# Early modulation with stationary weights, x loaded sooner, one bias for two streams, half a late chunk to TensorE, in a two-layer diffusion backbone

## The chip, the cores and the metric

The kernel is one program on one NeuronCore of a Trainium2 chip (trn2). The metric is the device time of one execution in microseconds (us); smaller is better. The engines are named as the profile names them: PE is TensorE (matmuls), PEld its weight loads, DVE is VectorE, ACT is ScalarE, POOL is GpSimd, SP is SyncE, which here only issues DMAs. Everything is computed in float32.

## The reference, cut to what matters

Two layers of a backbone over 512 latent and 256 context tokens, 1024 channels. Layer 0 mixes tokens with a 2-D Fourier transform and a linear map, layer 1 with differential attention; each is followed by a retrieval channel mixer that gathers 16 experts for each of 8 heads and each token. The change touches layer 0 alone, and there the vectors that modulate it:

```python
mod_l = (jax.nn.silu(c) @ w_mod[i] + b_mod[i])[:, None, :]          # latent stream
mod_c = (jax.nn.silu(c_ctx) @ w_mod[i] + b_mod[i])[None, None, :]    # context stream
sh1_l, sc1_l, ga1_l, sh2_l, sc2_l, ga2_l = jnp.split(mod_l, 6, axis=-1)
sh1_c, sc1_c, ga1_c, sh2_c, sc2_c, ga2_c = jnp.split(mod_c, 6, axis=-1)
hl = modulate(rmsnorm(xl, norm_g[i, 0]), sh1_l, sc1_l)
hc = modulate(rmsnorm(xc, norm_g[i, 0]), sh1_c, sc1_c)
yc, yl = fourier_mixer(hc, hl, four_w_out[j], ctx_out)
xl = xl + ga1_l * yl
hl = modulate(rmsnorm(xl, norm_g[i, 1]), sh2_l, sc2_l)
...
tokens = jnp.concatenate([hl.reshape(B * L, D), hc.reshape(B * C, D)], axis=0)
out = peer_ffn(tokens, peer_wq[i], peer_keys[i], peer_u[i], peer_v[i])
```

`w_mod[0]` is 1024 x 6144. The kernel cuts its columns into 12 chunks of 512: chunks 0 to 3 (shift 1 and scale 1) are the early ones, needed before the Fourier transform; chunks 4 to 11 are the late ones.

## The kernel before

All data live in one SBUF tensor, `arena`, and one PSUM tensor, `ps`, of eight banks of 512 floats. Places in `arena` are numbers at the head of the file, and buffers are reused by hand. Each engine has its own instruction stream, written out by hand in the order in which it runs; engines meet at semaphores, and a wait holds everything behind it on that engine.

**Early modulation.** `silu_c` holds silu(c) and silu(c_ctx) as 8 blocks of 128 rows x 2 columns. SP loads the four early chunks (`weights_in`, 2 MB each, as 8 blocks of 128 x 512) and the tokens x (`tiles_in`, 1 MB for two tiles of 128 tokens). On PE, `product(ch)` holds the two columns of `silu_c` stationary and moves 512 columns of weights, 8 matmuls to a 2 x 512 row pair (L669). ACT copies the row pair out of PSUM (`f_row`, L485), and `columns(ch)` (L677) turns it with matmuls of two moving columns into 128 x 2 columns in bank 3, four to a chunk. Of chunk 3, PE does only the first half of the depth; DVE sums the second half elementwise (`f_part`, L575 and L577), and PE reduces that over the partitions and adds it (L683). From bank 3, DVE makes shift and scale (`f_coef`, L587 to L596). A matmul instruction in float32 leaves two records on PE in the trace and two weight loads on PEld; every count behind an x in the timelines is of such records.

**Fourier transform.** `token_transform(g)` for eight groups (L692, L700) reads the normalised tokens; `channel_transform(g)` (L713 to L720) reads what ACT scaled with `f_coef` (L505 to L512). `fourier_out(i)` (L760, L775, L776) makes the seven items of the linear map.

**Late modulation.** DVE sums chunks elementwise over the depth: `late_sum(q)` takes half a chunk, 8 instructions of 128 x 512 (L267, L269). `late_spread(j)` on PE (L319) sums it over partitions into all of them, by a matmul with ones, and `late_out(j)` on DVE (L330) adds the bias, which POOL has loaded for each stream (`late_tables`, L243). One late chunk, `PE_CHUNK` 4, is done on PE instead (`late_product`, L769), copied by ACT as a row pair (L534) and spread by L316. `late_spread` 5 writes banks that `late_out` 3 must have read (the tuple in `late_spread`).

**After the opening.** The first tokens are normalised (L1677, L1685), turned (L1696) and scored (L1548, L1555, L1566), DVE picks experts (L1590 to L1656), and POOL gathers their rows, 1 MB to a gather (L2039, 768 in layer 0), into a ring of eight slots. The slots lie where the linear map's weights lay, so gathers 2 and 3 wait for 5 items of it and gather 4 for all 7. DVE takes the dot products (L1920) and PE sums the rows (L1839). Layer 1 follows the end of layer 0 and repeats the retrieval with 512 gathers.

Of the kernel before, what the change touches and what calls it, by code (L numbers as in the profile page):

```python
# [47 lines left out]
F_ROW_AT = 13312  # L48
# [10 lines left out]
F_LATE_ROW_AT = 28392  # L59
F_PLUS_AT = 28904  # L60
F_SP64_AT = 29416
F_LATE_W_AT = (29672, 31720, 18152, 34536)
# [13 lines left out]
F_PART_AT = 54224  # L76
# [52 lines left out]
def build(nc, x, cc, w_mod0, w_early1, w_late1, b_mod, norm_g, cols, four_w, diff_w_in, diff_lam, diff_g, diff_w_out, peer_wq,  # L129
# [35 lines left out]
    pick = pers[:, 96:100]  # L165
# [23 lines left out]
    SUMMED = [j for j in range(LATE) if j != PE_CHUNK]  # L189

# [20 lines left out]
    def late_buffer(q):  # L211

        return q % 3 if q < 2 * (LATE - 3) else q % 2 if q < 2 * (LATE - 2) else 3
# [7 lines left out]
    def late_buffer_free(i, q):  # L221

        if i == 0:
            return max([v + 1 for v in range(q) if late_buffer(v) == late_buffer(q)], default=0)
        return q - 1 if q >= 2 * (IN_STEPS + 2) else q - 3

    def late_acc(i, j, s):
        return at((F_LATE_ACC_AT[2 if j == 5 else j % 2] if i == 0 else LATE_A1_AT + 512 * (j % 2)) + 512 * s, 512)
# [26 lines left out]
    def late_sum(dve, i, q):  # L255
# [5 lines left out]
        if q % 2 == 0 and (i or j != 5):  # L261
            wait(dve, n + "spread", j - 1)
# [12 lines left out]
        if q % 2:  # L275
            last.then_inc(sem(n + "sum"), 1)
# [30 lines left out]
    def late_spread(pe, i, j):  # L307
        n = f"m{i}_late_"
        if i == 0 and j == PE_CHUNK:
            pe.wait_ge(sem("m0_late_row"), 1)  # L310
# [3 lines left out]
        for s in range(late_streams(i)):  # L314
            if i == 0 and j == PE_CHUNK:
                last = nc.tensor.matmul(late_bank(i, j, s), f_ident[0:2, s:s + 1].to_broadcast([2, P]), f_late_row,  # L316
                                        start=True, stop=True)
            else:
                last = nc.tensor.matmul(late_bank(i, j, s), late_ones(i), late_acc(i, j, s), start=True, stop=True)  # L319
        last.then_inc(sem(n + "spread"), 1)  # L320

    def late_out(dve, i, j):
# [3 lines left out]
        if j == 0:  # L326
            dve.wait_ge(sem(n + "bias"), 16 * (1 + 4 * late_streams(i)))
# [24 lines left out]
    f_late_row = at(F_LATE_ROW_AT, 512)[0:2, :]  # L352
# [7 lines left out]

    def f_weights(ch):
        return at(F_WMOD_AT + 4096 * ch, KD, 512)

    def f_row(ch):
        return at(F_ROW_AT + 512 * ch, 512)[0:2, :]

    def f_part(s):

        return at(F_PART_AT + 512 * s, 512)

# [52 lines left out]
    def fourier_sp(sp):  # L423
# [26 lines left out]
        late_load(sp, 0, 3, 2 * (LATE - 3))  # L450

    def fourier_pool(pool):
# [19 lines left out]
    def fourier_act(act):  # L472
# [3 lines left out]
        for lo, hi in ((0, LT), (LT, NT)):  # L476
# [54 lines left out]
    def late_row_out(act):  # L531

        act.wait_ge(sem("m0_late_product"), 1)
        nc.scalar.copy(f_late_row, bank(4)[0:2, :]).then_inc(sem("m0_late_row"), 1)  # L534

    def fourier_dve(dve):
# [3 lines left out]
        nc.vector.memset(pick, 0.0)  # L540
        dve.drain()
        nc.vector.memset(pick[:, 0:1], 1.0)
        nc.vector.memset(pick[:, 3:4], 1.0)
# [26 lines left out]
        dve.wait_ge(sem(f"mod_w{EARLY - 1}"), 16)  # L570
        for k in range(KD // 2, KD):
            for s in range(2):
                a, w, c = f_part(s), f_weights(EARLY - 1)[:, k, :], silu_c[:, k, s:s + 1]
# [1726 lines left out]
```

## Time and profile before

| | before |
|---|---|
| median of 3 runs | 3805.61 us (3804.53 to 3806.03) |
| profiled execution, its own time | 3802.85 us |
| its span | 3801.1 us |
| PE busy | 3287.8 us (86%) |
| DVE busy | 2754.6 us (72%) |
| ACT busy | 1635.6 us (43%) |
| POOL busy | 1502.1 us (40%) |
| software DMA queue, the gathers among it | 1378.99 MB, 88.3% of 16 DMA engines |

Busy shares are means over the whole span, whose stages have different limits. The opening, up to the steady gathering at about 175 us, is under 5% of it, and its own limits are read from its timelines. A timeline lists each engine's instructions in order of time, neighbours of one line merged, with the idle time before and what ended it in brackets. The trace's clock column shows what clock TensorE was granted: 1.00 is 2.4 GHz and 0.50 is 1.2 GHz. The records of that column begin some microseconds after PE's first matmul, and the column reads 1.00 where there is no record.

### The profile page before, as it was taken

The numbers are of one execution on the slowest core, as the hardware profiler recorded it, in microseconds if no ns is written. First come the engines' busy times: TensorE is split into PE (matmuls) and PEld (weight loads), VectorE is DVE, ScalarE is ACT, GpSimd is POOL, SyncE is SP. The second block draws the span as 40 slices with busy tenths as digits, with TensorE's granted clock in tenths as the row PEclk, the third lists the DMA queues.
The fourth block names the chain that finished last, engine by engine and source line by source line (L and its number), as shares of the span: only waits on it lengthen the run. The fifth ranks groups of instructions, "written<-read, shape, count | busy, mean of one in ns | idle before, by whom it ended". The sixth has DMA issues, their size and how long they took to land. (4 is left out here: it accounts for less than half of the span.)

```text
span 3801.1 us, 37144 instructions
## 1 busy us (share of the span) xinstructions
PE 3287.8 (86%) x9600; PEld 1646.8 (43%) x9600; DVE 2754.6 (72%) x6377; ACT 1635.6 (43%) x4797; POOL 1502.1 (40%) x1329
## 2 busy tenths in 40 slices
PE   8888888889898988999998888898788888888887
PEld 4333333334444443455554456644334333333332
DVE  7877677778898888566665567677877767767765
ACT  3244444445555544533333325534444444444443
POOL 1144444444444444445444410044444444444442
PEclk9999999999999999999999989999999999999999
DMA  9499999999999999999999981199999999999997
GB/s 393 173 419 410 419 420 412 419 419 402 419 399 393 418 419 419 399 420 418 420 414 420 416 309 42 64 403 419 420 420 408 419 420 414 405 420 417 415 412 329
DMA packets 204053, 1463.08 MB, mean 385 GB/s; under 512 B 23224, under 2 KB 23736, under 8 KB 28480
## 3 DMA queue, kind: packets, MB, share of 16 engines
q0 software_dynamic: 190784, 1378.99, 88.3%
q1 hardware_dynamic: 13056, 81.71, 5.3%
q8 instruction: 76, 1.25, 0.1%
q14 instruction: 137, 1.12, 0.1%
HBM read 1458.52 MB, written 2.10 MB: 384 GB/s over the span
## 5 line engine op out<-in xcount | busy, mean ns | idle before, releaser
L1839 PE MATMUL ps<-arena 128*128 128x512 f32 x4888 | 2341.3, 618 | 448.5 <-ACT arena L1887 444.3
L2039 POOL DMA_INDIRECT arena<-experts,arena x1280 | 1477.8, 1155 | 2022.4 <-PE ps L1839 1616.0
L1920 DVE CUSTOM_DVE_ANT_0 arena<-arena 128x1024 f32<-128x1024 f32 x1280 | 1557.7, 1224 | 775.7 <-DMA arena<-experts,arena 756.5
L1839 PEld LDWEIGHTS ps<-arena 128*128 128x128 f32 x4888 | 895.5, 194 | 1702.5 <-ACT arena L1887 876.8
L1876 ACT ACTIVATE arena<-arena 128x1 f32<-128x1 f32 x1280 | 258.1, 202 | 1585.7 <-DVE arena L1920 1575.1
L1887 ACT ACTIVATE arena<-arena 128x128 f32<-128x128 f32 x1222 | 490.7, 402 | 91.6 <-PE ps L1839 5.5
L1880 ACT ACTIVATE arena<-arena 128x1 f32<-128x1 f32 x1280 | 377.0, 295 | 91.8 <-issue 4.9
L1548 PE MATMUL ps<-arena 128*128 128x256 f32 x1280 | 289.5, 379 | 1.1 <-ACT arena L1701 1.1
L1548 PEld LDWEIGHTS ps<-arena 128*128 128x128 f32 x1280 | 241.8, 190 | 60.4 <-issue 30.1
L923 PE MATMUL ps<-arena 128*128 128x256 f32 x1024 | 236.2, 385 | 4.5 <-PEq L2045 4.5
L923 PEld LDWEIGHTS ps<-arena 128*128 128x128 f32 x1024 | 198.2, 194 | 59.5 <-issue 34.8
L1876 ACT ACT_TABLE_LOAD x91 | 116.8, 1283 | 6.6
L1920 DVE DVE_READ_ACCUMULATOR2_ANT arena<- 128x1 f32 x1280 | 104.8, 82 | 0.0
L1582 ACT ACT_TABLE_LOAD x79 | 101.4, 1283 | 1.4
L269 DVE SCALAR_TENSOR_TENSOR arena<-arena 128x512 f32<-128x512 f32 x98 | 69.3, 748 | 4.9 <-DMA arena<-w_mod 1.2
L1159 PE MATMUL ps<-arena 64*128 64x512 f32 (+1 forms) x256 | 66.6, 572 | 6.4 <-ACTq L1281 2.7
L1523 DVE SCALAR_TENSOR_TENSOR arena<-arena 128x1024 f32<-128x1024 f32 x55 | 70.4, 1280 | 0.0
L1277 ACT ACTIVATE arena<-ps,arena 128x768 f32<-128x768 f32 x64 | 57.6, 914 | 21.8 <-DVE arena L1351 21.6
L1349 DVE TENSOR_REDUCE arena<-ps 128x2 f32<-128x1536 f32 x32 | 56.2, 1755 | 14.5 <-PE ps L1159 12.9
L1647 DVE TENSOR_TENSOR arena<-arena 128x256 f32<-128x256 f32 x160 | 61.0, 422 | 7.3
L1566 PEld LDWEIGHTS ps<-arena 128*128 128x128 f32 x320 | 49.0, 195 | 38.9 <-issue 38.2
L252 POOL DMA_DIRECT2D arena<-w_late x16 | 8.5, 534 | 134.9 <-DVE arena L300 104.8
(222 smaller groups left out, 2097.9 us busy)
## 6 DMA issues: line engine op xcount, KB each, us to landing
arena<-experts,arena POOLq DMA_INDIRECT x1280
arena<-diff_w_in SPq DMA_DIRECT2D x20, 1024.0 KB, 8.3
arena<-w_late POOLq DMA_DIRECT2D x16, 1024.0 KB, 5.4
arena<-w_mod SPq DMA_DIRECT2D x14, 1024.0 KB, 10.3
arena<-peer_wq SPq DMA_DIRECT2D x12, 1024.0 KB, 16.5
arena<-w_mod SPq DMA_DIRECT2D x4, 2048.0 KB, 17.8
arena<-w_early SPq DMA_DIRECT2D x8, 1024.0 KB, 9.5
arena<-b_mod POOLq DMA_DIRECT2D x12, 512.0 KB, 17.1
```

What stands on the lines that cost most here:

```text
L269: last = nc.vector.scalar_tensor_tensor(out=a, in0=w[:, k, :], scalar=c, in1=a, op0=ALU.mult, op1=ALU.add)
L923: last = nc.tensor.matmul(bank(2 + i % 2, 256), a_tokens(t)[:, k, :], w[:, k, :], start=(k == 0), stop=(k == KD - 1))
L1159: last = nc.tensor.matmul(by_tile(score_ps(i)[:, c * K + lo * P:c * K + hi * P]), QT[64 * c:64 * c + 64, m, h, :], KT[64 * c:64 * c + 64, ...
L1523: last = nc.vector.scalar_tensor_tensor(out=a, in0=row, scalar=act_out[:, j:j + 1], in1=a, op0=ALU.mult, op1=ALU.add)
L1548: last = nc.tensor.matmul(q_ps, hT[:, k, :], w[:, k, :], start=(k == 0), stop=(k == KD - 1))
L1582: nc.scalar.activation(expo, shifted, ACT.Exp, accum_out=total)
L1839: last = nc.tensor.matmul(acc(t)[:, half * 512:(half + 1) * 512], diag[:, placed(n) % DIAGS, :], ring[:, slot_of(n), D + half * 512:D + (h ...
L1876: nc.scalar.activation(act_out[:, j:j + 1], dots[:, j:j + 1], ACT.Gelu)
L1880: weight = nc.scalar.activation(act_out[:, j:j + 1], act_out[:, j:j + 1], ACT.Copy, scale=gate_sb[:, u % AHEAD_UNITS, j:j + 1])
L1887: nc.scalar.activation(diag[:, placed(n) % DIAGS, :], pid, ACT.Copy, scale=act_out[:, j:j + 1]).then_inc(S("diag"), 1)
L1920: nc.vector.tensor_tensor_reduce(out=u_row, in0=u_row, in1=h_of(t), scale=1.0, scalar=0.0, op0=ALU.mult, op1=ALU.add, accum_out=dots[:, j: ...
L2039: nc.gpsimd.indirect_dma_start(out=ring[:, slot_of(n), :], out_offset=None, in_=experts, in_offset=bass.IndirectOffsetOnAxis(ap=idx_sb[:, ...
```

## The change

1. `product`, `columns`, `f_row`, `f_part` and `pick` go, and with them ACT's copies of row pairs, the 8 instructions of DVE on chunk 3 and three small memsets. The new `columns(ch)` holds each 128 x 128 block of the weights stationary and moves the two columns of `silu_c`: 4 column blocks x 8 depths, 32 matmuls to a chunk, 128 in all, summed in bank 3.
2. SP issues the third pair of x tiles ahead of chunks 2 and 3 instead of behind them.
3. The late bias is loaded once (4 DMAs instead of 8) into stream 0's place; `late_out` adds it for both streams, stream 1 first.
4. Of late chunk 5 (`HALVED`), DVE sums only the first half of the depth. POOL loads the second half (`PE_HALF`) to a buffer of its own; PE takes it behind `late_product` with 4 matmuls into bank 5, ACT copies that row pair too, and `late_spread` 5 adds it with 2 more matmuls.

```diff
-F_LATE_ROW_AT = 28392
+F_LATE_ROW_AT = (28392, 15360)
-F_LATE_W_AT = (29672, 31720, 18152, 34536)
+F_LATE_W_AT = (29672, 31720, 18152, 34536, 50920)
...
+    PE_HALF, HALVED = 9, 5
...
         for kind in range(2, 6):
-            for s in range(late_streams(i)):
-                place = (at((F_GA1_AT if i == 0 else A_GA1_AT) + s * D, D) if kind == 2
-                         else mod_row(MOD2_AT, kind % 3, s))
-                eng.dma_start(place, b_mod[i:i + 1, kind * D:(kind + 1) * D].to_broadcast([P, D])
-                              ).then_inc(sem(n + "bias"), 16)
+            place = at(F_GA1_AT if i == 0 else A_GA1_AT, D) if kind == 2 else mod_row(MOD2_AT, kind % 3, 0)
+            eng.dma_start(place, b_mod[i:i + 1, kind * D:(kind + 1) * D].to_broadcast([P, D])
+                          ).then_inc(sem(n + "bias"), 16)
...
         if i == 0 and j == PE_CHUNK:
-            pe.wait_ge(sem("m0_late_row"), 1)
+            pe.wait_ge(sem("m0_late_row"), 2)
...
-                last = nc.tensor.matmul(late_bank(i, j, s), late_ones(i), late_acc(i, j, s), start=True, stop=True)
+                both = i == 0 and j == HALVED
+                last = nc.tensor.matmul(late_bank(i, j, s), late_ones(i), late_acc(i, j, s), start=True, stop=not both)
+                if both:
+                    last = nc.tensor.matmul(late_bank(i, j, s), f_ident[0:2, s:s + 1].to_broadcast([2, P]), f_late_row(1),
+                                            start=False, stop=True)
...
-        for s in range(late_streams(i)):
-            last = nc.vector.tensor_tensor(late_place(i, ch, s), late_place(i, ch, s), late_bank(i, j, s), ALU.add)
+        for s in reversed(range(late_streams(i))):
+            last = nc.vector.tensor_tensor(late_place(i, ch, s), late_place(i, ch, 0), late_bank(i, j, s), ALU.add)
...
         sp.dma_start(f_cols, cols[0]).then_inc(sem("f_cols_in"), 16)
+        tiles_in(2)
         weights_in(2)
         weights_in(3)
-        tiles_in(2)
...
             pool.dma_start(at(F_LATE_PE_AT[half], 2048), w_mod0[EARLY + PE_CHUNK][:, 2048 * half:2048 * half + 2048]
                            ).then_inc(sem("m0_late_pe"), 16)
+        late_load(pool, 0, PE_HALF, PE_HALF + 1)
...
-            for ch in range(EARLY // 2) if lo == 0 else range(EARLY // 2, EARLY):
-                act.wait_ge(sem("m0_product"), ch + 1)
-                nc.scalar.copy(f_row(ch), bank(6 + ch % 2)[0:2, :]).then_inc(sem("m0_row"), 1)
...
+        act.wait_ge(sem("m0_late_product"), 2)
+        nc.scalar.copy(f_late_row(1), bank(5)[0:2, :]).then_inc(sem("m0_late_row"), 1)
...
-        dve.wait_ge(sem("m0_cols"), 1)
+        dve.wait_ge(sem("m0_product"), EARLY)
...
         late_sum(dve, 0, 8)
-        late_sum(dve, 0, 9)
...
-        def product(ch):
+        def columns(ch):
             pe.wait_ge(sem(f"mod_w{ch}"), 16)
-            wait(pe, "m0_row", ch - 1)
-            end = KD // 2 if ch == EARLY - 1 else KD
-            for k in range(end):
-                last = nc.tensor.matmul(bank(6 + ch % 2)[0:2, :], silu_c[:, k, :], f_weights(ch)[:, k, :],
-                                        start=(k == 0), stop=(k == end - 1))
+            for b in range(4):
+                o = 2 * (4 * ch + b)
+                for k in range(KD):
+                    last = nc.tensor.matmul(f_cols_ps[:, o:o + 2], f_weights(ch)[:, k, b * P:(b + 1) * P],
+                                            silu_c[:, k, :], start=(k == 0), stop=(k == KD - 1))
             last.then_inc(sem("m0_product"), 1)
...
-        product(0)
-        product(1)
+        for ch in range(EARLY):
+            columns(ch)
         pe.wait_ge(sem("e0_tables"), 32)
-        columns(0)
-        product(2)
-        columns(1)
-        product(3)
-        columns(2)
-        columns(3)
...
+        pe.wait_ge(*late_landed(0, PE_HALF))
+        for k in range(KD // 2, KD):
+            last = nc.tensor.matmul(bank(5)[0:2, :], silu_c[:, k, :], late_weights(0, PE_HALF)[:, k % 4, :],
+                                    start=(k == KD // 2), stop=(k == KD - 1))
+        last.then_inc(sem("m0_late_product"), 1)
```

On PE, from the start of the program to the token transform, the kernel before has these instructions (output<-input, output's shape, how many in a row):

```order
L669 MATMUL ps<-arena 2x512 x16
L677 MATMUL ps<-arena 128x2 x4
L669 MATMUL ps<-arena 2x512 x8
L677 MATMUL ps<-arena 128x2 x4
L669 MATMUL ps<-arena 2x512 x4
L677 MATMUL ps<-arena 128x2 x5
L683 MATMUL ps<-arena 128x2 x2
```

and three more pairs of L677 and L683. The changed kernel has:

```order
L648 MATMUL ps<-arena 128x2 x128
L656 MATMUL ps<-arena 128x128 x2
L656 MATMUL ps<-arena 128x256 x2
L664 MATMUL ps<-arena 128x128 x2
L656 MATMUL ps<-arena 128x128 x2
```

28 instructions with 512 moving columns and 24 with two have become 128 with two, whose stationary operand changes each time; the token transform (L692 before, L656 now) follows directly.

On DVE, from the last step of the first tiles' norm to the coefficients (`f_coef`), before:

```order
L566 TENSOR_TENSOR arena<-arena 128x1024
L575 TENSOR_SCALAR arena<-arena 128x512 [waits mod_w3]
L575 TENSOR_SCALAR arena<-arena 128x512
L577 SCALAR_TENSOR_TENSOR arena<-arena 128x512 x6
L548 RECIPROCAL arena<-arena 128x2 [waits f_rms,x_in2]
L552 TENSOR_SCALAR arena<-arena 128x1024
L555 SCALAR_TENSOR_TENSOR arena<-arena 128x1024
L559 SCALAR_TENSOR_TENSOR arena<-arena 128x1024
L267 TENSOR_SCALAR arena<-arena 128x512 [waits m0_late_w0]
L267 TENSOR_SCALAR arena<-arena 128x512
L269 SCALAR_TENSOR_TENSOR arena<-arena 128x512 x6
L587 TENSOR_TENSOR arena<-ps,arena 128x16 [waits m0_cols,f_cols_in]
```

and after:

```order
L557 TENSOR_TENSOR arena<-arena 128x1024
L539 RECIPROCAL arena<-arena 128x2 [waits f_rms,x_in2]
L543 TENSOR_SCALAR arena<-arena 128x1024
L546 SCALAR_TENSOR_TENSOR arena<-arena 128x1024
L550 SCALAR_TENSOR_TENSOR arena<-arena 128x1024
L263 TENSOR_SCALAR arena<-arena 128x512 [waits m0_late_w0]
L263 TENSOR_SCALAR arena<-arena 128x512
L265 SCALAR_TENSOR_TENSOR arena<-arena 128x512 x6
L567 TENSOR_TENSOR arena<-ps,arena 128x16 [waits m0_product,f_cols_in]
```

The eight instructions on chunk 3 are gone; the coefficients now wait for PE's fourth chunk (`m0_product`).

On PE, around the late chunk that PE computes itself, before:

```order
L769 MATMUL ps<-arena 2x512 [waits m0_late_read,m0_late_pe]
L769 MATMUL ps<-arena 2x512 x7
L316 MATMUL ps<-arena 128x512 [waits m0_late_read,m0_late_row]
L316 MATMUL ps<-arena 128x512
L319 MATMUL ps<-arena 128x512 [waits m0_late_read,m0_late_sum]
L319 MATMUL ps<-arena 128x512
L775 MATMUL ps<-arena 64x512 [waits f_evict]
```

and after:

```order
L727 MATMUL ps<-arena 2x512 [waits m0_late_read,m0_late_pe]
L727 MATMUL ps<-arena 2x512 x7
L731 MATMUL ps<-arena 2x512 [waits m0_late_w4]
L731 MATMUL ps<-arena 2x512 x3
L312 MATMUL ps<-arena 128x512 [waits m0_late_read,m0_late_row]
L312 MATMUL ps<-arena 128x512
L316 MATMUL ps<-arena 128x512 [waits m0_late_read,m0_late_sum]
L318 MATMUL ps<-arena 128x512
L316 MATMUL ps<-arena 128x512
L318 MATMUL ps<-arena 128x512
L738 MATMUL ps<-arena 64x512 [waits f_evict]
```

Four instructions of L731 and two of L318 have come in, between `late_product` and the item behind it.

## Rows read from the trace of the kernel before

**Rows 1.** The page, part 2: GB/s moved in 40 equal slices of the span.

```profile
GB/s 393 173 419 410 419 420 412 419 419 402 419 399 393 418 419 419 399 420 418 420 414 420 416 309 42 64 403 419 420 420 408 419 420 414 405 420 417 415 412 329
```

**Rows 2.** Timeline of PE (start us, us, engine line op names shapes xcount [idle <-releaser]).

```profile
9.02 9.05 PE L669 MATMUL ps<-arena 128*2 128x512 f32 x16 [9.02 <-DMA arena<-w_mod]
19.03 7.03 PE L669 MATMUL ps<-arena 128*2 128x512 f32 x16 [0.96 <-DMA arena<-w_mod]
...
42.63 1.78 PE L692 MATMUL ps<-arena 128*128 128x128 f32 x8
...
103.09 7.03 PE L769 MATMUL ps<-arena 128*2 128x512 f32 x16
110.78 1.98 PE L316 MATMUL ps<-arena 2*128 2x512 f32 x4 [0.67 <-ACT arena L534]
118.89 3.67 PE L319 MATMUL ps<-arena 128*128 128x512 f32 x4 [6.13 <-DVE arena L330]
122.49 3.65 PE L775 MATMUL ps<-arena 128*64 128x512 f32 x8
...
171.99 3.62 PE L1548 MATMUL ps<-arena 128*128 128x256 f32 x16
```

**Rows 3.** Timeline of POOL: two of the expert gathers.

```profile
149.64 1.01 POOL L2039 DMA_INDIRECT arena<-experts,arena  x1 [38.09 <-DVE arena L1656]
...
172.43 0.94 POOL L2039 DMA_INDIRECT arena<-experts,arena  x1 [13.74 <-PE ps L760]
```

**Rows 4.** Timeline of DVE in the opening.

```profile
29.17 0.88 DVE L575 TENSOR_SCALAR arena<-arena 128x512 f32<-128x512 f32 x2 [1.61 <-DMA arena<-w_mod]
30.13 4.39 DVE L577 SCALAR_TENSOR_TENSOR arena<-arena 128x512 f32<-128x512 f32 x6
...
43.71 0.26 DVE L587 TENSOR_TENSOR arena<-ps,arena 128x16 f32<-128x16 f32 x2 [0.16 <-issue]
...
57.33 5.88 DVE L269 SCALAR_TENSOR_TENSOR arena<-arena 128x512 f32<-128x512 f32 x8 [1.19 <-DMA arena<-w_mod]
...
73.57 1.28 DVE L330 TENSOR_TENSOR arena<-arena,ps 128x512 f32<-128x512 f32 x2 [0.73 <-DMA arena<-b_mod]
...
117.46 2.48 DVE L330 TENSOR_TENSOR arena<-arena,ps 128x512 f32<-128x512 f32 x4
```

**Rows 5.** Timeline of PE: runs of short matmuls elsewhere in the program.

```profile
39.63 0.61 PE L683 MATMUL ps<-arena 128*128 128x2 f32 x4
...
1561.42 3.73 PE L857 MATMUL ps<-arena 2*128 2x2 f32 x32
...
2365.47 1.50 PE L1182 MATMUL ps<-arena 128*128 128x128 f32 x12
...
2385.93 2.93 PE L1182 MATMUL ps<-arena 128*128 128x128 f32 x12
...
2451.66 1.84 PE L1223 MATMUL ps<-arena 128*128 128x1 f32 x16
```

**Rows 6.** Stretches (A:B length, busy us of PE, PEld, DVE, ACT, POOL, PEclk, DMA, GB/s).

```profile
43.90:47.30 3.40, 3.40 (x14) 3.04 (x13) 3.12 (x8) 1.65 (x4) 3.40 (x7) 0.51 1.01 412
1561.40:1565.10 3.70, 3.70 (x34) 3.67 (x33) 0.00 (x0) 3.50 (x7) 0.94 (x1) 1.00 0.98 356
1566.20:1569.60 3.40, 3.40 (x6) 1.34 (x5) 3.24 (x7) 3.25 (x5) 1.52 (x1) 0.50 0.98 407
...
2382.00:2388.80 6.80, 6.13 (x22) 4.35 (x22) 3.88 (x13) 0.61 (x2) 0.00 (x0) 0.50 0.01 2
```

**Rows 7.** Weight loads by line and form, whole span (xcount | busy us, mean ns | idle).

```profile
L669 PEld LDWEIGHTS ps<-arena 128*2 128x2 f32 x56 | 4.6, 88 | 29.3 <-issue 27.4 <-DMA arena<-w_mod 1.9
...
L683 PEld LDWEIGHTS ps<-arena 128*128 128x128 f32 x16 | 2.1, 190 | 0.1
```

**Rows 8.** Weight loads by form in the stretch 2386 to 2388.7.

```profile
L1182 PEld LDWEIGHTS ps<-arena 128*128 128x128 f32 x12 | 2.6, 329 | 0.7 <-issue 0.7
```

**Rows 9.** PE by form in the stretch 9 to 13.2.

```profile
L669 PE MATMUL ps<-arena 128*2 128x512 f32 x6 | 4.8, 958 | 9.0 <-DMA arena<-w_mod 9.0
```

More of the change, by code:

```diff
@@ L47 @@
 F_GAIN_AT = 12288
-F_ROW_AT = 13312
 F_AB_AT = 54736
@@ L223, in late_buffer_free @@
         if i == 0:
-            return max([v + 1 for v in range(q) if late_buffer(v) == late_buffer(q)], default=0)
+            return max([v + 1 - (v > PE_HALF) for v in range(q) if late_buffer(v) == late_buffer(q)], default=0)
         return q - 1 if q >= 2 * (IN_STEPS + 2) else q - 3
     def late_acc(i, j, s):
-        return at((F_LATE_ACC_AT[2 if j == 5 else j % 2] if i == 0 else LATE_A1_AT + 512 * (j % 2)) + 512 * s, 512)
+        return at((F_LATE_ACC_AT[2 if j == HALVED else j % 2] if i == 0 else LATE_A1_AT + 512 * (j % 2)) + 512 * s, 512)
     def late_ones(i):
@@ L260, in late_sum @@
         dve.wait_ge(*late_landed(i, q))
-        if q % 2 == 0 and (i or j != 5):
+        if q % 2 == 0 and (i or j != HALVED):
             wait(dve, n + "spread", j - 1)
@@ L274, in late_sum @@
         last = dve.drain()
-        if q % 2:
+        if q % 2 or i == 0 and j == HALVED:
             last.then_inc(sem(n + "sum"), 1)
@@ L315, in late_spread @@
             if i == 0 and j == PE_CHUNK:
[L316 removed]
+                last = nc.tensor.matmul(late_bank(i, j, s), f_ident[0:2, s:s + 1].to_broadcast([2, P]), f_late_row(0),
                                         start=True, stop=True)
             else:
[L319 removed]
+                both = i == 0 and j == HALVED
[3 more added lines that the diff above has]
+                                            start=False, stop=True)
         last.then_inc(sem(n + "spread"), 1)
@@ L569, in fourier_dve @@
         norm(0, LT)
[L570 to L573, printed above, removed]
-                if k == KD // 2:
-                    last = nc.vector.tensor_scalar(a, w, c, None, ALU.mult)
-                else:
-                    last = nc.vector.scalar_tensor_tensor(out=a, in0=w, scalar=c, in1=a, op0=ALU.mult, op1=ALU.add)
-            if k < KD - 1:
-                dve.drain()
-        last.then_inc(sem("m0_part"), 1)
         norm(LT, NT)
@@ L663, in fourier_pe @@
     def fourier_pe(pe):
-        def product(ch):
+        def columns(ch):
             pe.wait_ge(sem(f"mod_w{ch}"), 16)
-            wait(pe, "m0_row", ch - 1)
-            end = KD // 2 if ch == EARLY - 1 else KD
-            for k in range(end):
-                last = nc.tensor.matmul(bank(6 + ch % 2)[0:2, :], silu_c[:, k, :], f_weights(ch)[:, k, :],
-                                        start=(k == 0), stop=(k == end - 1))
-            last.then_inc(sem("m0_product"), 1)
-        def columns(ch):
-            pe.wait_ge(sem("m0_row"), ch + 1)
             for b in range(4):
                 o = 2 * (4 * ch + b)
-                last = nc.tensor.matmul(f_cols_ps[:, o:o + 2], f_row(ch)[:, b * P:(b + 1) * P], f_ident[0:2, 0:2],
-                                        start=True, stop=(ch < EARLY - 1))
-                if ch == EARLY - 1:
-                    if b == 0:
-                        pe.wait_ge(sem("m0_part"), 1)
-                    for s in range(2):
-                        last = nc.tensor.matmul(f_cols_ps[:, o:o + 2], f_part(s)[:, b * P:(b + 1) * P],
-                                                pick[:, 2 * s:2 * s + 2], start=False, stop=(s == 1))
-            if ch == EARLY - 1:
-                last.then_inc(sem("m0_cols"), 1)
+                for k in range(KD):
+                    last = nc.tensor.matmul(f_cols_ps[:, o:o + 2], f_weights(ch)[:, k, b * P:(b + 1) * P],
+                                            silu_c[:, k, :], start=(k == 0), stop=(k == KD - 1))
+            last.then_inc(sem("m0_product"), 1)
         def token_transform(g):
```

21 lines of the change are left out of this document (6 added, 15 removed).

## The prediction

> **What bounds the kernel now.** First the slices of the page [rows 1]: each is 95 us. From the third on, DMA moves about 419 GB/s, but for the attention stage, so both retrieval stages are paced by the bytes of their gathers. The second slice, 95 to 190 us, moves only 173 GB/s. Nothing in it is short of bandwidth; the gathers merely have not begun. Gathering that is paced by bytes takes as long wherever it starts, so **what moves its start moves the end by as much**. The chain of waits does not reach back into the opening, so its limit is read from PE's timeline [rows 2]: from 19.03 us on PE hardly stops. It makes the early modulation up to 42.63, both transforms, the linear map, and ends the last item at 171.99. The first gather waits for DVE's indices at 149.64, and the one at 172.43 for PE's last item [rows 3]. PE is idle for long in one place only, 6.13 us ahead of 118.89, for DVE's `late_out` 3 [rows 2, 4]. So PE's order sets the start, with DVE beside it in that one place.
>
> **Part 1, the early modulation.** Removed from PE is what lies between 9.02 and 42.63: 28 instructions with 512 moving columns, 7.03 us to eight, and 24 short ones. Removed from DVE are 1.61 us of waiting, 0.88 and 4.39 us [rows 4], but DVE gains nothing by it: it waits for `m0_product` 4 ahead of `f_coef`, and behind that wait stand `late_sum` 1 to 8, the folds and every `late_out`. ACT's row copies were off the path. Added are 128 instructions, 256 records on PE. Everything hangs on the price of one record, whose stationary operand is new each time.
>
> At TensorE's full clock three rows bear on it [rows 5]: L1223, 128 x 128 stationary and one column moving, 1.84 us for 16, 0.115 us each; L857, 3.73 for 32, 0.117; L683, 0.61 for 4, 0.15, most of whose excess is the length of the last record. Not the moving columns but the weight load sets that: a load takes 88 ns for 2 columns and 190 for 128 [rows 7].
>
> The **clock** is what I do not grant. The stretch of L857 keeps PE and PEld busy 3.70 us of 3.70, at a clock of 1.00, with dense matmuls ahead and behind; from 1566.20 on it is 0.50, 1.2 GHz, although PE never stopped [rows 6]. In this very opening it is 0.51 from 43.90 to 47.30, right behind the short matmuls of L677 and L683. So a run of matmuls with two columns loses the clock, however busy it looks. And the program starts low, though the clock column has no record there yet: the first 16 records of L669 take 9.05 us and the next 16 take 7.03 [rows 2], and those of the first 4.2 us last 958 ns in the mean [rows 9]. Nothing in the new opening is dense, so I take 1.2 GHz from the first matmul to the last of `columns`.
>
> The low clock also slows weight loads. L1182 (128 x 128 on both sides) takes 1.50 us for 12 at full clock and 2.93 at 0.50 [rows 5, 6], 0.244 each; its loads there take 329 ns each, and 2.6 us for 12, or 0.217 each [rows 8]. Twice the 0.115 of L1223 is 0.23. I take **0.23 us a record**, the nearest kind doubled, and keep 0.21 (twice L1223 without its last record's length) and 0.26 (twice L683 likewise) as ends. 256 x 0.23 is 58.9 us. Started at 9.02 as before, and with chunks 1 to 3 landing long before they are wanted, it ends at 67.9, where L692 began at 42.63: **+25.3 us** (20.1 at 0.21, 33.0 at 0.26).
>
> Here the Trainium skill speaks against my price: "TensorE: Matmul & The Clock Gate", section "LDWEIGHTS (loading the stationary operand)", gives a weight load as its columns over 1.2, without regard to the clock. By that the low clock would cost the new opening nothing; the 190 and 329 ns of the rows disagree, and rows decide.
>
> **The transform behind it.** It begins at the low clock and has to win it back. Before, 3.40 us of it ran low [rows 6], a loss of half, 1.7. After, I expect the same length to twice that: 1.7 to 3.4. Net 0 to +1.7, taken as **+0.8**.
>
> **Part 2, x sooner.** One MB goes ahead of chunks 2 and 3. The second norm leaves DVE's path, but DVE waits for PE's columns anyway. Worth 0. Chunk 2 comes 2.5 us later (1 MB at 0.4 MB/us, rows 1), and PE at the low clock reaches it some 20 us after that. If PE were quick this cover would go, and up to 2.5 us with it.
>
> **Part 3, one bias.** 2 MB less and a wait of 0.73 us gone on DVE [rows 4]; DVE's work at that place only has to be done by `late_spread` 5, 45 us on. Its other wait, 1.19 us for a late chunk, goes as well, since loads have 25 us more to land. Both are in the lead of DVE below and worth 0 by themselves. SP's queue does hold the linear map's weights behind `m0_product` 2, now at about 38.5 us, but their fold stands behind three `late_sum`s at about 86.
>
> **Part 4, half a chunk.** DVE drops a half chunk, 5.88 us, the length of the eight at 57.33 [rows 4], and arrives at `late_out` 3 that much, the two waits, and about 0.8 us at `f_coef` sooner relative to PE (it began 1.08 us behind L692's start, 43.71 against 42.63, and now waits for PE alone): 8.6 in all, more than the 6.13 of stall. PE adds 4 instructions to `late_product`, half of 7.03, and two to `late_spread` 5. From the end of L769 (110.12) PE then goes: 3.5 for the half, 0.67 for ACT's second row copy, 1.8 for `late_spread` 4, 3.6 for the eight records of `late_spread` 5. That is 119.7, where L775 began at 122.49: **-2.8 us**. If DVE's lead fails the term is between 0 and +2; if ACT's copy hides it is -3.5. The next stop, the turn of the first tokens, waits for a DVE that is earlier still.
>
> **Sum.** 25.3 + 0.8 - 2.8 = +23.3. On the profiled execution's own 3802.85 that is 3826.2; the median of the three runs is 2.8 above it, and so is the forecast: **3829 us**. I find nothing that would absorb the delay: all of it lies ahead of the first gather, in a slice in which DMA is partly idle already [rows 1].
>
> **Rivals.**
> *The clock or the loads hold (W), not slower.* Place: `columns`. The continuous stream of weight loads keeps the clock up, or the low clock does not bind them. For it: the short matmuls of L857 themselves still ran at 1.00, and the clock fell only behind them. Against it [rows 6, 8]: that run was 3.7 us long and this one would be ten times that. Price at 0.115: chunk 1 starts when it lands, 19.03, then 192 x 0.115 = 22.1, ends 41.1, up to 1.5 before 42.63; the low stretch behind may go too (-1.7), and the half chunk gives its -2.8: -6.0, **3800 us**. It decides at (42.63 + 2.8 - 19.03) / 192 = 0.138 us a record: below that nothing is lost, and above it the kernel is slower.
> The Trainium skill has a rule for it: the same page, section "Why this matters for your kernels", wants TensorE kept busy without gaps to keep its throughput. By that the new opening would keep its clock; the stretch of L857 shows an engine without a gap that lost it.
>
> *The clock comes and goes (M).* It is up for part of the stretch, as it was up in the short matmuls of before until about 43.9 [rows 6]. With half of the 256 at 0.115 the stretch is 14.7 us shorter, +8.6: **3814 us**.
>
> *The opening is slack (S).* The retrieval stage catches up, because the late weight loads that share its DMA are done sooner, or PE's wait for the last items was not what held it. For it: single gathers begin at 149.64 though the stream starts at 172.43. Then perhaps a third of 23.3 is lost again: **3821 us**.
>
> *Accumulation costs (A).* Eight matmuls in a row sum into the same two columns, which no row with so few columns shows for more than two. At 0.26: +31, **3837 us**.
>
> **How the numbers follow.** My own case 0.65, A 0.12, S 0.05, M 0.08, W 0.10. The likeliest gives 3829. Its bounds are 20.1 + 0 - 3.5 = +16.6, 3822, and 33.0 + 1.7 - 0 = +34.7, 3840. Leaving W and the better half of M out (about 14 in 100) the range is 3814 to 3841. About 0.2%, 7.6 us, is what a measurement of this kernel can tell from no change. W at 3800 lies within it, with 0.02 for faster and 0.08 for same; M adds 0.02 to same. Slower holds the rest: 0.87, with 0.11 for same and 0.02 for faster.
>
> **What would show it.** The clock column over the stretch of the two-column matmuls: 0.50, or no record yet, until after the last one; 1.00 is W. Their 256 records: 59 us long, 0.23 apart, weight loads near 330 ns. L656 (the token transform) starting near 68. No idle time, or under 1 us, ahead of `late_spread` 5. The first gather near 173, and the span longer by as much as that has moved from 149.64. I am wrong in part 1 if the records are 0.115 apart; wrong in part 4 if PE still waits for DVE there; wrong on what carries to the end if the first gather moves and the end does not.

## The result, and the profile after

| | before | after |
|---|---|---|
| median | 3805.07 us (4 runs, 3804.53 to 3806.03) | 3828.8 us (4 runs, 3827.07 to 3831.52) |
| ratio after to before | | 1.0063, 95% interval 1.0045 to 1.008 |
| profiled execution, its own time | 3802.85 us | 3827.07 us |
| its span | 3801.1 us | 3825.2 us |
| PE busy | 3287.8 us | 3327.9 us |
| DVE busy | 2754.6 us | 2742.9 us |

The kernel became slower by 24 us, and the forecast of 3829 us was met. The terms behind it were not all met: two of them were off in opposite ways. A second set of runs of both kernels, further down, gave 1.0069 (1.0055 to 1.0083).

The page's slices are read against [rows 1]. They are 96 us long now:

```profile
GB/s 311 165 389 407 420 420 413 420 419 401 412 402 411 397 419 419 399 420 420 414 420 420 417 312 84 23 405 419 420 420 413 420 419 415 403 419 414 415 416 329
```

The first slice lost 82 GB/s, the second 8 and the third 30. From the fourth on no loss lasts: single slices differ by up to 42 GB/s, one way and the other. The time went into the opening.

PE's timeline in the opening (columns as in [rows 2]):

```profile
8.94 54.75 PE L648 MATMUL ps<-arena 128*128 128x2 f32 x256 [8.94 <-DMA arena<-w_mod]
63.55 2.91 PE L656 MATMUL ps<-arena 128*128 128x128 f32 x8
...
124.90 7.03 PE L727 MATMUL ps<-arena 128*2 128x512 f32 x16
131.76 3.60 PE L731 MATMUL ps<-arena 128*2 128x512 f32 x8
136.02 1.98 PE L312 MATMUL ps<-arena 2*128 2x512 f32 x4 [0.67 <-ACT arena L529]
137.93 1.12 PE L316 MATMUL ps<-arena 128*128 128x512 f32 x2
138.99 1.12 PE L318 MATMUL ps<-arena 2*128 2x512 f32 x2
140.04 1.88 PE L316 MATMUL ps<-arena 128*128 128x512 f32 x2
141.84 2.07 PE L318 MATMUL ps<-arena 2*128 2x512 f32 x2
143.84 5.25 PE L738 MATMUL ps<-arena 128*64 128x512 f32 x8
...
150.02 3.65 PE L738 MATMUL ps<-arena 128*64 128x512 f32 x8
...
194.95 3.62 PE L1511 MATMUL ps<-arena 128*128 128x256 f32 x16
```

Each line stands against one of [rows 2], and the difference comes in steps. The 256 records take 54.6 us to the start of the token transform, which begins at 63.55 instead of 42.63: 20.9 us. The late product begins at 124.90 instead of 103.09: 21.8. The mirror item (the item of the linear map whose stationary operand has 64 columns, L738) begins at 143.84 instead of 122.49: 21.4. But the first four of its matmuls take 5.25 us where they took 3.65, as the next ones at 150.02 do again, and the last item ends at 194.95 instead of 171.99: 23.0. POOL's first gather has moved by the same 23.0 from 149.64, and the one behind the last item by 22.95 from 172.43 (POOL's timeline, [rows 3]):

```profile
172.61 1.01 POOL L2002 DMA_INDIRECT arena<-experts,arena  x1 [39.25 <-DVE arena L1619]
...
195.38 0.94 POOL L2002 DMA_INDIRECT arena<-experts,arena  x1 [13.71 <-PE ps L718]
```

The weight loads of the new columns, by line and form over 0 to 70 us, against [rows 7, 8]:

```profile
L648 PEld LDWEIGHTS ps<-arena 128*128 128x128 f32 x256 | 54.7, 333 | 8.9 <-issue 8.9
```

A load lasts 333 ns, as at the low clock in [rows 8], not 190, and the loads follow each other without a gap at 54.7 / 256 = 0.214 us. The clock column does not help here: it has no record before 68.5 us and reads 1.00 by default, so that the low clock of these loads is read from their length. Behind the late product it does help. The stretches of PE (columns: length, busy us, PEclk, DMA share, GB/s):

```profile
131.80:136.00 4.20, 3.56 (x9) 1.00 0.55 183
136.00:140.20 4.20, 4.18 (x9) 1.00 1.00 419
140.20:147.00 6.80, 6.80 (x8) 0.51 0.58 245
```

PE was busy 4.18 us of 4.20 and then lost half its clock for 6.8 us, although there was no stall for DVE any more. DVE (as in [rows 4]) waits for PE now:

```profile
63.79 0.26 DVE L567 TENSOR_TENSOR arena<-ps,arena 128x16 f32<-128x16 f32 x2 [21.19 <-PE ps L648]
...
138.04 1.28 DVE L330 TENSOR_TENSOR arena<-arena,ps 128x512 f32<-128x512 f32 x2 [7.06 <-PE ps L312]
```

### The profile page after: what moved, and what is told of

Same layout as the page of the kernel before. It is cut to its first block and busy times, and to the rows that moved or that the text cites. A ratio compares the mean times of both kernels' runs of the same rounds, so it can differ in the third digit from the quotient of the medians.

```text
span 3825.2 us, 37435 instructions
## 1 busy us (share of the span) xinstructions
PE 3327.9 (87%) x9764; PEld 1697.3 (44%) x9764; DVE 2742.9 (72%) x6358; ACT 1634.6 (43%) x4794; POOL 1490.5 (39%) x1326
## 3 DMA queue, kind: packets, MB, share of 16 engines
q14 instruction: 137, 1.12, 0.1%
## 5 line engine op out<-in xcount | busy, mean ns | idle before, releaser
L1240 ACT ACTIVATE arena<-ps,arena 128x768 f32<-128x768 f32 x64 | 57.6, 915 | 20.9 <-DVE arena L1314 20.7
L648 PE MATMUL ps<-arena 128*128 128x2 f32 x256 | 54.7, 353 | 8.9 <-DMA arena<-w_mod 8.9
## 6 DMA issues: line engine op xcount, KB each, us to landing
arena<-w_mod SPq DMA_DIRECT2D x4, 2048.0 KB, 18.8
```

## The experiments

Two theories at the start. **C**: the columns are slow because TensorE runs at 1.2 GHz and their weight loads follow its clock. **L**: 128 x 128 loads with hardly anything to move cost that for another reason. And on the half chunk: **R**, the low clock behind it comes from matmuls with a contraction of two rows; **G**, from the pause for ACT (what is expected of e8 counts the products with two stationary columns under G too). Every kernel ran beside the kernel before on the same chip; a ratio is to that. A profile is one execution, and the time from the first gather to the end differs between these kernels by up to 9 us for reasons of its own (see the last section), so places in the opening are read from the profiles and verdicts on the total from the ratios.

### Parts 2 to 4 alone (e1_old_rows)

```diff
-        for ch in range(EARLY):
-            columns(ch)
+        product(0)
+        product(1)
...
+        columns(0)
+        product(2)
...
```

with `f_row`, `f_part` and `pick` as before.

> Parts 2 to 4 alone: the changed kernel with the early modulation of before (row products, f_row, f_part). Theory T, from the trace of the changed kernel: part 4 does not pay, since the granted clock falls right behind the added half product (0.50 from 140.2 us) and the item behind it runs 1.6 us longer; against the kernel before it gives +1 us, some 3806 (3804 to 3808). Rival P, the prediction's own term: -2.8 us, 3802. If P holds, part 1 must cost 26 us and not the 21.8 that PE's timeline shows up to the linear map.

Ratio 1.0014 (1.0005 to 1.0024), +5.4 us by the medians. The token transform starts at 42.69 as before, the first gather at 153.75 instead of 149.64. PE's timeline around the late chunk:

```profile
115.52 1.98 PE L315 MATMUL ps<-arena 2*128 2x512 f32 x4 [0.66 <-ACT arena L542]
117.43 1.12 PE L319 MATMUL ps<-arena 128*128 128x512 f32 x2
118.49 2.06 PE L321 MATMUL ps<-arena 2*128 2x512 f32 x2
120.48 2.07 PE L319 MATMUL ps<-arena 128*128 128x512 f32 x2
122.48 2.07 PE L321 MATMUL ps<-arena 2*128 2x512 f32 x2
124.49 5.76 PE L787 MATMUL ps<-arena 128*64 128x512 f32 x8
```

Two records at full clock take 1.12 us; the next six of the spread take 2.06 to 2.07 a pair, and the item behind 5.76 instead of 3.65. The clock stood at 0.50 from 118.4 to 128.7 us. The term of -2.8 us is wrong in its sign: these parts together cost some 4 to 5 us, more than theory T had (+1). Not all of that is the half chunk. The late product begins at 104.40 instead of 103.09, so 1.3 of the 4.1 us at the first gather are lost ahead of it: x goes ahead of chunk 3, DVE waits 4.21 us for that chunk instead of 1.61, its coefficients come later, and the token transform waits 1.02 us for ACT at 48.68. The changed kernel has no sum on DVE that needs chunk 3 and pays nothing for this.

### Part 1 alone (e2_cols_only)

```diff
-        late_load(sp, 0, 3, PE_HALF)
+        late_load(sp, 0, 3, 2 * (LATE - 3))
...
-        tiles_in(2)
         weights_in(2)
         weights_in(3)
+        tiles_in(2)
```

and the bias for each stream and `late_sum` 9 as before.

> Part 1 alone: two-column matmuls in the kernel before, x, bias and half chunk as before. Theory T: 256 records at 0.213 us at the low clock put the token transform 20.9 us later, the transform gives 0.9 more, and DVE comes 2 to 3 us earlier to the place where PE waits for it (6.1 us before): +19 to +22, 3824 to 3827. Rival P: +26 or more, 3831, because something behind the opening adds to it. Rival S: part of the delay is taken up later, +14 or less, 3819.

Ratio 1.0058 (1.0044 to 1.0072), +22.0 us. PE makes the columns from 8.97 to 63.58. In its timeline this is left of the wait for DVE, 6.13 us in [rows 2]:

```profile
137.14 3.75 PE L318 MATMUL ps<-arena 128*128 128x512 f32 x4 [1.84 <-DVE arena L332]
```

So even without the half chunk 4.3 us of the wait went away: 1.9 because DVE's own waits had gone, 0.8 because DVE begins its coefficients 0.24 us behind the token transform and no longer 1.08, and 1.6 because PE itself comes later, from the token transform to the late product (61.7 us instead of 60.5) and in the spread behind it. That spread has a contraction of two rows, and the clock fell in the middle of it, at 134.5 us, 0.8 us before the wait began, though this kernel has no half chunk. The first gather is at 168.17, 18.5 us later than before. The total moved by 22.0, the upper end of T, and nothing was taken up later: S falls.

### Wide columns (e3_wide)

```diff
-                    last = nc.tensor.matmul(f_cols_ps[:, o:o + 2], f_weights(ch)[:, k, b * P:(b + 1) * P],
-                                            silu_c[:, k, :], start=(k == 0), stop=(k == KD - 1))
+                    last = nc.tensor.matmul(PS[:, 2048 + o:2048 + o + P].rearrange("p (r s) -> p r s", s=2),
+                                            f_weights(ch)[:, k, b * P:(b + 1) * P],
+                                            silu_c[:, k, :].unsqueeze(1).to_broadcast([P, P // 2, 2]),
+                                            start=(k == 0), stop=(k == KD - 1))
```

with `o = P * (4 * ch + b)`, and `f_coef` reading the first two of each 128 columns.

> The changed kernel with one edit: each of the 128 matmuls moves the same two columns 64 times over (128 moving columns into 128 PSUM columns, of which the first two are read). Same weight loads, same number of instructions, more moving columns. If it is the clock that makes the records cost 0.213 us (theory C), PE gets 2.4 GHz after the first microseconds, a record costs 0.107 to 0.12, the token transform starts at 40 to 43 us instead of 63.6, and the kernel takes 3804 to 3808. If the low clock has another cause, or weight loads of 128 x 128 cost 0.213 for another reason (theory L), the transform starts at 63 us or later and the time is 3829 or more.

Ratio 1.001 (1.0001 to 1.0019), +3.2 us: of the change's 24 us some 20 are gone, with 64 times as many columns to move. PE's timeline:

```profile
9.06 9.80 PE L648 MATMUL ps<-arena 128*128 128x128 f32 x64 [9.06 <-DMA arena<-w_mod]
19.10 7.41 PE L648 MATMUL ps<-arena 128*128 128x128 f32 x64 [0.24 <-DMA arena<-w_mod]
27.88 14.56 PE L648 MATMUL ps<-arena 128*128 128x128 f32 x128 [1.37 <-DMA arena<-w_mod]
42.28 1.47 PE L658 MATMUL ps<-arena 128*128 128x128 f32 x8
```

and the weight loads of the second stretch, grouped by line and form:

```profile
L648 PEld LDWEIGHTS ps<-arena 128*128 128x128 f32 x191 | 21.5, 191 | 2.0 <-DMA arena<-w_mod 2.0
```

The same loads last 191 ns instead of 333 and follow at 0.113 us. C holds, L falls (e7 below shows the same with the two moving columns left as they are); PE now waits for the weights to land. What is left of the loss stands behind the half chunk: the first gather is at 154.72, 5.1 us later than before, and the stretches of this run read (columns as in [rows 6])

```profile
113.00:116.70 3.70, 3.03 (x7) 0.75 (x5) 0.43 (x1) 1.92 (x4) 0.00 (x0) 0.98 0.98 403
116.70:130.40 13.70, 13.70 (x16) 3.58 (x16) 7.18 (x11) 0.00 (x0) 0.00 (x0) 0.51 0.46 193
```

13.7 us at half the clock, with PE busy in all 13.70 of them.

### The ones first (e4_ones_first)

```diff
                     late_product(pe)
+                    late_ones_part(pe)
                     late_spread(pe, 0, 4)
```

where `late_ones_part` is the two matmuls with ones of `late_spread` 5, which then only adds the half row.

> The changed kernel with one order changed on PE: behind the half product the two matmuls with ones of late_spread 5 come first (dense, 1.8 us), then late_spread 4, then the two matmuls that add the half row. The 0.67 us in which PE waited for ACT's row copy has work in it. Theory G (the idle gap makes the clock fall at 140.2 us): no low clock there, the mirror item is back from 5.25 to 3.65 us, about -3 us, 3826. Theory R (the clock falls because of the matmuls whose contraction has two rows, L312 and L318, gap or no gap): the clock falls again, and only the gap is saved, -0.7 us, 3828.

Ratio 1.0048 (1.0034 to 1.0062), +18.8 us, against 1.0069 for the changed kernel run again (below); the intervals overlap. In the profile the first gather is at 170.20, 2.4 us earlier than in the changed kernel, more than the 0.7 that R had: the clock stood at 0.51 for 3.4 us, from 141.4 on, and not for 6.8. PE has no pause there in its timeline, and yet the mirror item is slow:

```profile
135.80 1.98 PE L327 MATMUL ps<-arena 128*128 128x512 f32 x4
137.71 1.98 PE L312 MATMUL ps<-arena 2*128 2x512 f32 x4
139.53 1.88 PE L319 MATMUL ps<-arena 2*128 2x512 f32 x4
141.34 5.34 PE L745 MATMUL ps<-arena 128*64 128x512 f32 x8
```

The pause is not needed for the clock to fall: G falls as the only cause. That the two rows are the cause is not shown by this run; e8 tests it.

### Wide columns without the half chunk (e5_wide_no_half)

```diff
-        late_load(pool, 0, PE_HALF, PE_HALF + 1)
...
         late_sum(dve, 0, 8)
+        late_sum(dve, 0, 9)
```

on the kernel with wide columns.

> The wide columns (two columns moved 64 times over), x sooner and one bias, but no half chunk: DVE sums all of chunk 5 as before. Theory T: the token transform starts at 42.3 us as in the run with wide columns, nothing is low behind it, DVE is some 3 us nearer to PE at the place of the stall, and the late chunk costs what it cost before: 3 to 5 us less than the wide kernel with the half chunk, so -2 to -1 against the kernel before. Rival: the half chunk is not what cost the run with wide columns its 5 us at the first gather; then it stays at +3.

Ratio 1.0005 (0.9996 to 1.0014), +2.1 us by the medians where -2 to -1 was expected, first gather at 150.31, 4.4 us earlier than with the half chunk and 0.7 later than before. The half chunk's price shows again. The rest was not as expected: DVE is not nearer, PE waits 6.12 us for it at 119.54, because DVE itself waits 3.68 us for late weights at 58.52, where it waited 1.19 [rows 4].

### Parts 2 and 3 alone (e7_rest_no_half)

The kernel of e1 with the half chunk taken out by the same edit.

> Parts 2 and 3 alone: x sooner and one bias, the row products of before, no half chunk. Theory T: within 1.5 us of the kernel before (x sooner makes chunk 3 land later for DVE's part sum, the bias wait of 0.7 us goes), first gather at 149 to 151 us, so that the +5 us of the run with old rows belong to part 4. Rival: x sooner or the bias costs 3 us or more, with the wait for chunk 3 (4.2 us instead of 1.6 in the run with old rows) on the path.

Ratio 0.9996 (0.9987 to 1.0005), first gather at 150.10. The total cannot be told from that of before, as predicted for both parts. The opening is not unchanged, though: the clock fell at 40.8 us instead of 43.9, the late product begins at 105.23, 2.1 us later than before, and PE's wait for DVE took that up (4.46 us instead of 6.13). Of the 4.1 us of e1 at the first gather, 3.65 belong to part 4 (153.75 against 150.10). This run also shows the very form of the new columns at both clocks in one place, L688, 128 x 128 stationary and two columns moving, in the fourth chunk, where the clock fell at 40.8 us. PE's timeline:

```profile
39.61 0.61 PE L688 MATMUL ps<-arena 128*128 128x2 f32 x4
...
41.55 1.02 PE L688 MATMUL ps<-arena 128*128 128x2 f32 x4
```

and the stretches of PE (length, busy us, PEclk, DMA share, GB/s):

```profile
38.40:40.80 2.40, 2.40 (x20) 1.00 1.02 423
41.00:42.70 1.70, 1.70 (x8) 0.50 1.03 429
```

The weight loads of L688 last 189 ns in the mean from 39.5 to 40.6 us and 323 ns from 41.2 to 43.9, with the same operands and columns. So the length of the load goes with the granted clock, and not with what is moved.

### Full rows (e8_wide_full_rows)

```diff
-F_LATE_ROW_AT = (28392, 15360)
+F_LATE_ROW_AT = (15872, 15360)
...
-f_ident[0:2, s:s + 1].to_broadcast([2, P]), f_late_row(0),
+f_ident[:, s:s + 1].to_broadcast([P, P]), at(F_LATE_ROW_AT[0], 512),
```

on the kernel with wide columns, and the same for row 1. The other 126 rows are multiplied by zero.

> The kernel with wide columns and half chunk, with one edit: the matmuls that spread a late row contract over all 128 partitions instead of two (the stationary column of the identity is zero in the others, so the sum is the same). Same number of instructions, same 512 moving columns. Theory R (the clock is lost through the matmuls with a contraction of two rows): the low clock at 116.7 us does not come, or is half as long, and the item behind is back from 6.2 to 3.7 us: -3 to -6 us against the wide kernel, about 3800. Theory G (it is the pause for ACT's row copy, or the products with two stationary columns before it): the low clock comes as it did, 3805.

Ratio 0.9996 (0.9987 to 1.0005), 1.0010 (1.0001 to 1.0019) without the edit; the intervals overlap, so the trace has to decide. The same number of matmuls with the same 512 moving columns, in PE's timeline:

```profile
116.84 1.98 PE L312 MATMUL ps<-arena 128*128 128x512 f32 x4 [0.67 <-ACT arena L529]
118.66 1.02 PE L316 MATMUL ps<-arena 128*128 128x512 f32 x2
119.52 1.02 PE L318 MATMUL ps<-arena 128*128 128x512 f32 x2
120.37 1.02 PE L316 MATMUL ps<-arena 128*128 128x512 f32 x2
121.23 1.02 PE L318 MATMUL ps<-arena 128*128 128x512 f32 x2
122.18 3.65 PE L740 MATMUL ps<-arena 128*64 128x512 f32 x8
```

and the stretch of all engines (columns as in [rows 6]):

```profile
116.80:130.40 13.60, 13.56 (x31) 4.47 (x32) 9.74 (x15) 1.33 (x3) 0.00 (x0) 1.00 0.60 253
```

The clock is 1.00 over the stretch in which it was 0.51, with the pause of 0.67 us still there. First gather at 149.35 instead of 154.72, though this late product began at 105.71, 2.0 us later than in e3 (e9 says why). R holds: the sixteen records with a stationary operand of two columns, the eight more of the half product, the pause and the item with 64 columns are all still there, and none of them alone, nor all together, made the clock fall here.

### Full rows and the ones first (e9_wide_full_ones)

Both edits together, those of e8 and e4.

> As the kernel with wide columns and full rows, and the two matmuls with ones of late_spread 5 first, so that PE does not wait for ACT's copy. Both theories of the low clock are served: neither a pause nor a contraction of two rows. Theory T: no low clock between 105 and 135 us, first gather at 147 to 148 us, 2 us less than the kernel before by the prediction's term for the half chunk. If the low clock comes all the same, it is due to the products with two stationary columns (L727, L731), 12 of them in a row, or to the 64-column item behind.

Ratio 0.9996 (0.9987 to 1.0005). The mirror item starts at 121.49, the first gather is at 148.65, 1.0 us earlier than before; the 147 to 148 expected was missed by 0.7. PE waits 2.03 us for DVE ahead of 75.96 and then has 3.4 us at half the clock, as in e8 and e10; those put its late product at 105.75. The wide kernels e3 and e5 wait 1.7 us at the same place, keep the clock and begin the late product at 103.75. So 2 us of difference between wide kernels lie ahead of the late product and have nothing to do with its rows. No gain that the runs can tell.

### The reload of x later (e10_x_again_later)

```diff
         pool.wait_ge(sem("f_norm"), 2)
+        pool.wait_ge(sem("m0_late_used"), 3)
```

> The kernel with wide columns, full rows and ones first, with one edit: POOL loads x again only behind the third late_sum, so that those 3 MB do not stand ahead of the late weights. In the traces with wide columns DVE waits 4.0 us for late weights at 58.8 us, PE then waits 1.7 us for DVE at 75 us, and the granted clock is 0.50 for 3.4 us from 76.6. Theory X (the reload of x is what delays the weights): these three go, the first gather moves from 148.65 to 145 to 146 us, and the kernel takes 4 us less than the kernel before. Rival: the queue is full of other bytes (four_w, b_mod), the wait stays at 3 us or more, and the time is that of the run with full rows and ones first, 1 us less than before.

Ratio 0.9997 (0.9988 to 1.0006), first gather at 148.55. POOL issues the loads of x from 55.5 us on instead of 46.2, and DVE still waits 3.93 us until 58.79. X falls; which bytes stand ahead of those late weights was not settled.

### The changed kernel again (e11_after_again)

No edit.

> The changed kernel once more, beside the others on one chip. 23 to 25 us over the kernel before; the same two stretches at the low clock, up to 68 us and from about 140 us.

Ratio 1.0069 (1.0055 to 1.0083), +26.5 us by the medians, a little more than the 23 to 25 expected. The stretch at half the clock behind the late product lasts 13.7 us in this profile, twice that of the first, and the first gather is at 176.17 instead of 172.61. The stretch (columns as in [rows 6]):

```profile
137.60:151.30 13.70, 13.70 (x16) 3.43 (x15) 6.46 (x10) 0.10 (x1) 0.00 (x0) 0.51 0.50 211
```

### The half chunk with the clock kept (e12_old_full_rows)

The kernel of e1 with the edit of e8.

> Parts 2 to 4 with the row products of before, as in the run with old rows, and one edit: the late rows are spread by matmuls that contract over 128 partitions. It gives the half chunk with the clock kept. Theory T: the low clock at 118 us does not come; the first gather is at 147 to 149 us against 150.1 without the half chunk and 153.75 with it as the change has it: the prediction's -2.8 us was right for a PE at full clock, and the clock turned it into +3.6. If the first gather is at 150 us or later, DVE's lead or ACT's copy was mis-sized too.

Ratio 0.9998 (0.9989 to 1.0007), against 1.0014 (1.0005 to 1.0024) in e1 with rows of two. The medians are apart by -0.8 and +5.4 us from the kernel before; the intervals just touch. In PE's timeline:

```profile
115.62 1.98 PE L315 MATMUL ps<-arena 128*128 128x512 f32 x4 [0.66 <-ACT arena L542]
...
120.97 3.65 PE L787 MATMUL ps<-arena 128*64 128x512 f32 x8
...
132.32 5.41 PE L1560 MATMUL ps<-arena 128*128 128x256 f32 x16 [1.10 <-ACT arena L1713]
```

The spread runs at full clock, and the mirror item starts at 120.97, where it started at 124.49 in e1, 122.95 in e7 and 122.49 before. So up to that item the half chunk gains 2.0 us against e7 once the clock is kept. Counted from the start of the late product to that of the mirror item it is 16.47 us here and in e8, against 19.40 before and 18.94 in the changed kernel: 2.9 less with the clock kept, which is the term of the prediction, and 0.5 less with the clock lost. The first gather, at 149.82, keeps only 0.3 of the 2.0: the clock fell for 3.4 us at 132.7, and L1560 took 5.41 us instead of 3.72. That stretch stands behind the transposes and short waits of the first tokens' turn, but e8, e9 and e10 have the same ones there and kept the clock, so its cause is not shown. T is right on the clock and half right on the size.

## Why the prediction was right

**The chain of reasoning held.** PE's order in the opening set the start of the gathers, and the end moved with it: the first gather by 23.0 us, the profiled time by 24.2. In eleven further runs the two never parted by more than about 7 us, against a difference of 20 to be explained.

**Part 1, the clock: right.** Forecast at 1.2 GHz from the first matmul to the last; the loads of 333 ns against 191 in e3, where only the number of moving columns differs, show it. Rivals W and M fell with that. The records of one form at both clocks in e7, 189 ns a load and 323, say the same without any change of the matmul.

**Part 1, the size: too high by 4.4 us.** The step that failed is "I take 0.23 us a record". It came from doubling the 0.115 of L1223, whose 16 records include the tail of the last one, once in 16; over 256 records there is no such tail. The records came at 0.213. The lower end, 0.21, which took that tail off, was right, and 2.6 / 12 of [rows 8] was nearer than what I chose. Rival A, that sums into the same two columns cost extra, would have needed 0.26 and is refuted by the same number. The term was 20.9 us and not 25.3.

**The rule that spoke against it.** The Trainium skill, "TensorE: Matmul & The Clock Gate", section "LDWEIGHTS (loading the stationary operand)", gives a load without regard to the clock. Here the loads of one form followed at 0.214 us at the low clock and at 0.113 at the full one (e3).

**The transform: right.** +0.8 forecast; 21.8 - 20.9 = 0.9 measured between the two starts.

**Parts 2 and 3: right**, 0.9996 in e7. They are worth 0 in the changed kernel because its PE and DVE do not need chunk 3 early; with the row products e7 began the late product 2.1 us later, hidden by the wait for DVE. That SP's queue and DVE's wait on `m0_product` would cost nothing held too: between the token transform and the last item PE waits only for ACT, as long as before.

**Part 4: wrong in its sign.** The wait of 6.13 us went, DVE's lead was there, and ACT's pause was the 0.67 us of the sum. The step that failed is the pricing of the eight records of `late_spread` 5 and of the item behind at the full clock. With four more matmuls whose stationary operand has two columns, and two more whose contraction has two rows, PE ran into 6.8 us (13.7 in the second profile) at 1.2 GHz. The eight records took 5.9 us, from 137.93 to 143.84, where the sum had 3.6, and the item behind them 5.25 instead of 3.65; these 2.3 and 1.6 are what the term missed. From the late product to the last item the change lost 23.0 - 21.8 = 1.2 us in the first profile instead of gaining 2.8, 4.4 in the second (26.5 at the first gather, 22.1 at the late product), and 2.8 in e1 (4.1 and 1.3). The rows of two are the part that the runs show (e8, e12); what the four matmuls with two stationary columns add to it was not tested by themselves. I had used a rule of this kind for the columns, "a run of matmuls with two columns loses the clock", and did not ask whether PE's work at the other place was dense by the same measure.

**What carried the total.** 4.4 us too much in part 1 and 4.0 too little in part 4 cancelled: 23.3 was forecast, and the first gather moved by 23.0. The total was met partly by luck, and on the second set of runs, at 26.5 us, it would have been 3 us off; the direction and the bulk of it were not luck. One slip in the chances changed nothing: 0.08 of W and 0.02 of M make 0.10 for same, not 0.11.

## What to carry to other kernels

Swapping the operands of a thin matmul so that the big one stands still cuts the moving columns, but PE's time is then that of the weight loads. Here, with nothing but such matmuls from the start of the program, the clock stayed low and a load took 333 ns instead of 190: 128 instructions took 54.6 us with two columns and 33 us, waits for landing among them, with 128. Look in the trace of before for the granted clock behind any run of such matmuls, and price the new one at that clock. A busy PE is no proof of a full clock: ahead of the fall PE was busy 2.40 of 2.40 us in e7 and 4.18 of 4.20 in the changed kernel. A matmul that contracts over two rows can be made to contract over 128 at the same length, 1.98 us for four records in both (L312 in the changed kernel and in e8).

## What the runs showed of the hardware that was not expected

The granted clock stood at 0.51 for 13.7 us with PE busy in all of them, on 512 moving columns per matmul (e3, 116.7 to 130.4 us; again in e11). Among that work were matmuls with a contraction of two rows and an item with a stationary operand of 64 columns. Contracting over 128 rows in the former, with the same columns, the same instructions and zeros for the added rows, kept it at 1.00 (e8). Over all runs: with two rows the low stretch behind the half product lasted 6.8 us (first profile), 13.7 (e11), 10.2 (e1), 13.7 (e3) and 3.4 (e4); with 128 rows there was none in e8, e9, e10 and e12. Each is one profile, and the other falls of the clock (e8 to e10 at 75.9 to 76.9 us, e12 at 132.7) show that a sequence that kept it in one execution can lose it in another. Why the low stretch was 6.8 us in one profile of the changed kernel and 13.7 in another was not settled.

From the first gather to the end the span differs by up to 9 us between kernels that are the same there (3801.1 - 149.6 = 3651.5 before, 3799.3 - 154.7 = 3644.6 in e3, 3822.0 - 168.2 = 3653.8 in e2). A few us won in the opening can therefore not be read from one profile's span.
